# A residual block on eight NeuronCores: the difference of two products kept in the third PSUM bank

## The chip, the cores and the metric

The kernel runs on one Trainium2 chip, on eight cores at once, with no traffic between the cores. Each core works through its own program with five engines: TensorE (PE in the profile; PEld is its weight load), VectorE (DVE), ScalarE (ACT), GpSimd (POOL) and SyncE (SP). The engines run side by side, each through its own queue in order, and wait for one another by semaphores. The metric is the device time of the slowest core in microseconds (us), the median of three runs.

## The reference

One layer of an encoder trunk over four sequences of 2048 tokens, width 2048, float32:

```python
h = rmsnorm(x, norm1_g)
b_a, c_a, v_a, v_b, g_a, g_b = split(h @ w_in)              # 1024 x4, 2048 x2
u = causal_depthwise_conv(c_a * v_a, conv_w, conv_b)        # 3 taps
y_a = (b_a * u) @ w_a_out
y_b = einsum("bsgc,gcd->bsgd", multiscale_pool(v_b), w_pool) * pool_scale
merged = sigmoid(g_a + gb_a) * y_a + sigmoid(g_b + gb_b) * y_b
x = x + merged @ w_o
x = x + swiglu(rmsnorm(x, norm2_g), w_ffn_gate, w_ffn_up, w_ffn_down)   # d_ff 5632
return rmsnorm(x, final_g)
```

## The kernel before

Each core takes 1024 tokens, kept transposed: features on the 128 partitions, two halves of 512 tokens on the free axis. Almost all large matrix products are done by a Strassen scheme: a 2x2 block product with seven block products, here P0 to P6, in place of eight. One **group** makes two output tiles of 128 features for both token halves, that is four results of 128x512, in three PSUM banks X, Y and Z. Two sets of three banks are used in turn (`parity`, L522; `par` is the set, and `tS`, `tD`, `tE` are three scratch tiles in SBUF for each set). Each product is eight matmuls of 128x128 by 128x512 in bf16 (four in the down projection).

`PSPEC` (L493) lists the seven products in the order in which TensorE does them, with the bank, the weight operand, the moving operand, and whether the bank is begun anew. P0 begins X, P1 begins Y, P2 begins Z, then P3 adds to X, P4 to Y, P5 to Z and P6 to X. After P3, bank X holds the second half of the first output tile (C12); after P4, Y holds the first half of the second tile (C21). The other two results need sums with what the banks held earlier. `common` (L527) has those: after P0 ScalarE copies X to `tS`; after P1 VectorE makes `tD` = Y - `tS`; after P2 VectorE makes `tS` = Z + `tD`; after P4 VectorE makes `tS` = `tS` - Y. After P5, `c11` (L538) makes Z + `tD`, the first half of the first tile; after P6, `c22` (L542) makes X + `tS`, the second half of the second tile. A product that adds to a bank has to wait until the earlier reader of that bank is through: P3 for the copy of X, P4 for `tD`, P5 for `tS` = Z + `tD`, P6 for the reader of C12 in X.

`run_group` (L507) writes the order. At step s it emits product s, then the list `urg[s - 1]`, which holds what reads the result of product s - 1, then a share of the background work: `pump` takes from `queue` the length of the queue divided by the steps that are left, rounded up, so that five entries in a group of seven steps go at steps 0 to 4, one at each, and nine go two, two, one, one and so on. What reads P6 is the `carry`, emitted after P0 of the next group. `prep` (L466) puts the five weight sums of the next unit into the queue, each a VectorE addition of 128x1024 bf16. In the feed-forward groups `sums_later` (L1169) adds four sums of activations after every second group and one after the others. So what VectorE does between two readers of PSUM is set by these lists and not by the hardware.

The stages, by units: a start with plain products, then ten groups of the convolution and pooling branch (units 6 to 15, loop at L864, kinds cv, vb and b), 16 gate groups (L965; plain products of the two mixers stand between P1 and P5), eight groups of the output projection with the residual sum (wo, L1056), a plain stretch after the second norm, then the feed-forward (L1208): 40 groups of gate and up projections (ff) and, for four of the five chunks of hidden features, eight groups of down projection (dn, two to a unit, four units to a chunk), whose four results are added to the residual. The last chunk and the first go through plain products.

In a cv group the `carry` ends with `conv_tail` (L579): a scaling on ScalarE, then two VectorE additions of 128x1024 f32 put at the head of the queue. In the residual groups (wo and dn), `residual` (L1018) adds each piece to `x1v` by itself: four additions on VectorE straight from the banks, and two on GpSimd, of `tD` after P2 and of the final `tS` after P4. In wo, `stat_hooks` (L1043) adds squares on ScalarE and sums of squares on GpSimd. Each unit's weights come by one DMA, issued on GpSimd's queue.

## Time and profile before

| what | value |
|---|---|
| median of 3 runs | 1492.33 us (1492.06 to 1493.19) |
| profiled execution, span of the slowest core | 1491.0 us |
| spans of the eight cores | 1485.5 to 1491.0 us |
| TensorE busy | 1427.2 us, 96% |
| VectorE busy | 1077.1 us, 72% |
| ScalarE busy | 289.7 us, 19% |
| GpSimd busy | 275.7 us, 18% |
| chain that ended last | TensorE 85%, VectorE 5%, issue 5% |

The profiled execution is told by its span, from the first to the last instruction of its slowest core; its own time outside that span is not given, and the median of the runs lies 1.3 us above the span. The busy share of TensorE is modelled (a matmul is shown for 0.38 us, while the next starts 0.216 us after it), so what TensorE loses is read from the starts of its matmuls, and from the idle time that the timeline gives in brackets with the engine that ended it. `arena` is the SBUF store in which all tiles lie, `ps` the eight PSUM banks; line 397 is the helper of all two-operand operations and line 416 the matmul of the seven-product groups.

### The profile page before, as it was taken

To read this page: it belongs to the slowest core of one execution; us is meant where nothing else is said; L and a number is where in the kernel's file an instruction comes from. 1 tells how busy PE (TensorE), PEld (TensorE's weight loads), DVE (VectorE), ACT (ScalarE), POOL (GpSimd) and SP (SyncE) were. 2 spreads that over 40 slices of the span, in tenths; PEclk is the share of its full clock that TensorE was granted. 3 is DMA by queue.
4 is the path that set the end of the run, shared out by engine and by line. 5 is a ranking of instruction groups with operands and counts; after the bars stand their busy time and mean duration, and the time that the engine had idled before them with its cause. 6 is when DMAs were issued, how large, how long until landed. Compare 5 with 4: busy or idle time off the path is not lost.

```text
span 1491.0 us, 19797 instructions; the slowest of 8 cores (1485.5 to 1491.0 us)
## 1 busy us (share of the span) xinstructions
PE 1427.2 (96%) x6727; PEld 645.6 (43%) x6862; DVE 1077.1 (72%) x1674; ACT 289.7 (19%) x474; POOL 275.7 (18%) x287
## 2 busy tenths in 40 slices
PE   8999999999999999999999999999999999999993
PEld 3444444444444444444444344434443444344441
DVE  4877788666677678476767976797679766976444
ACT  4521111122122223330011011101111111011143
POOL 0200000000000046520000420042004200420075
PEclk9999999999999999999999999999999999999996
DMA  9835426345544495534444444444444444444425
GB/s 235 166 64 91 78 52 103 66 76 85 95 79 83 75 264 116 92 57 85 85 85 85 85 85 85 85 85 86 85 85 85 81 89 86 82 79 91 87 55 201
DMA packets 26162, 143.04 MB, mean 96 GB/s; under 512 B 3024, under 2 KB 3280, under 8 KB 11472
## 3 DMA queue, kind: packets, MB, share of 16 engines
q0 software_dynamic: 17568, 116.40, 44.4%
q1 hardware_dynamic: 8496, 25.37, 5.0%
q8 instruction: 56, 0.92, 0.2%
q14 instruction: 42, 0.34, 0.1%
HBM read 249.77 MB, written 8.39 MB: 173 GB/s over the span
## 4 chain that ended last, share of the span: by engine, by line
PE 85%; DVE 5%; issue 5%; POOL 1%; ACT 1%; DMA 1%; POOLq 0%; DVEq 0%; SPq 0%; ACTq 0%
PE ps L416 72%; PE ps L624 8%; DVE arena L397 4%; PE ps L1274 2%; PE ps L1189 2%; POOL arena L397 1%; PE ps L571 1%; DMA arena<-x_t 1%; ACT arena L407 1%; DVE arena L403 1%; PE ps L595 0%; ACT ps L407 0%; ACT L407 0%; DVEq L193 0%; POOLq L251 0%
## 5 line engine op out<-in xcount | busy, mean ns | idle before, releaser
L416 PE MATMUL ps<-arena 128*128 128x512 bf16 x5250 | 1163.6, 380 | 31.3 <-DVE arena L397 24.0
L416 PEld LDWEIGHTS ps<-arena 128*128 128x128 bf16 x5360 | 521.4, 98 | 670.4 <-issue 57.4
L397 DVE TENSOR_TENSOR arena<-ps,arena 128x512 f32<-128x512 f32 (+2 forms) x660 | 451.2, 699 | 259.6 <-PE ps L416 186.5
L397 DVE TENSOR_TENSOR arena<-arena 128x1024 bf16<-128x1024 bf16 (+6 forms) x721 | 489.3, 710 | 17.6 <-ACT arena L407 7.6
L397 POOL TENSOR_TENSOR arena<-arena 128x512 f32<-128x512 f32 (+1 forms) x161 | 210.0, 1317 | 221.7 <-DVE arena L397 162.4
L437 POOL DMA_DIRECT2D arena<-wpack x105 | 57.0, 543 | 809.9 <-PE ps L416 527.9
L400 ACT COPY arena<-ps 128x512 f32<-128x512 f32 (+1 forms) x134 | 74.1, 560 | 432.1 <-PE ps L416 352.1
L624 PE MATMUL ps<-arena 128*128 128x512 bf16 x624 | 139.8, 379 | 1.7 <-POOL arena L397 0.5
L407 ACT ACTIVATE arena<-arena 128x512 f32<-128x512 f32 (+1 forms) x139 | 85.5, 625 | 243.9 <-DVE arena L397 202.7
L397 DVE TENSOR_TENSOR arena<-arena,ps 128x512 f32<-128x512 f32 x106 | 72.5, 684 | 77.8 <-PE ps L416 77.8
L624 PEld LDWEIGHTS ps<-arena 128*128 128x128 bf16 x640 | 62.3, 98 | 79.9 <-issue 8.1
L407 ACT ACTIVATE arena<-arena,prm 128x512 f32<-128x512 f32 (+2 forms) x94 | 69.8, 754 | 97.0 <-DVE arena L397 85.7
L407 ACT ACTIVATE arena<-ps 128x512 f32<-128x512 f32 x50 | 29.7, 597 | 207.0 <-PE ps L416 185.8
L403 DVE SCALAR_TENSOR_TENSOR arena<-arena,prm,ps 128x512 bf16<-128x512 f32 (+1 forms) x72 | 49.0, 740 | 27.4 <-ACT ps L407 19.2
L1274 PE MATMUL ps<-arena 128*128 128x512 bf16 x251 | 55.2, 379 | 0.3
L407 ACT ACTIVATE arena<-ps,prm 128x512 f32<-128x512 f32 x32 | 22.0, 687 | 160.2 <-PE ps L416 101.1
L446 POOL DMA_DIRECT2D arena<-wpack x16 | 8.5, 530 | 173.9 <-PE ps L416 173.9
L1274 PEld LDWEIGHTS ps<-arena 128*128 128x128 bf16 x256 | 25.1, 98 | 30.5 <-issue 0.6
L571 PE MATMUL ps<-arena,ones 128*128 128x512 f32 (+1 forms) x42 | 23.0, 667 | 8.5 <-DVE arena L397 3.9
L403 DVE SCALAR_TENSOR_TENSOR arena<-arena,prm 128x1024 f32<-128x1024 f32 (+1 forms) x20 | 21.2, 1070 | 10.6 <-ACT arena L407 8.3
L1189 PE MATMUL ps<-arena 128*128 128x512 bf16 x125 | 27.6, 379 | 0.2
L403 DVE SCALAR_TENSOR_TENSOR arena<-ps,prm,arena 128x512 f32<-128x512 f32 x32 | 23.8, 743 | 0.0
(28 smaller groups left out, 104.2 us busy)
## 6 DMA issues: line engine op xcount, KB each, us to landing
arena<-wpack POOLq DMA_DIRECT2D x106, 1024.0 KB, 9.4
arena<-x_t SPq DMA_DIRECT2D x8, 1024.0 KB, 15.0
arena<-x_t SPq DMA_DIRECT2D x16, 512.0 KB, 14.9
out<-arena SPq DMA_DIRECT2D x32, 256.0 KB, 2.9
arena<-wpack POOLq DMA_DIRECT2D x16, 320.0 KB, 4.1
arena<-x_t SPq DMA_DIRECT2D x1, 128.0 KB, 2.6
prm<-sparams SPq DMA_DIRECT2D x1, 64.0 KB, 2.8
pos_sb<-pos SPq DMA_DIRECT2D x1, 8.0 KB, 12.0
```

The source lines that it names most:

```text
L397: em.op(eng, lambda e: e.tensor_tensor(out=out, in0=a, in1=b, op=op), reads, writes)
L400: em.op("act", lambda e: e.copy(out=out, in_=a), reads, writes)
L403: em.op(eng, lambda e: e.scalar_tensor_tensor(out=out, in0=a, scalar=s, in1=b, op0=op0, op1=op1), reads, writes)
L407: em.op("act", lambda e: e.activation(out=out, in_=a, func=f, **kw), reads, writes)
L416: ins = e.matmul(out, lhs(k), rhs(k), start=(start and k == 0), stop=(k == n - 1), skip_group_check=True)
L437: em.op("pool", lambda e: e.dma_start(out=ba(RAW[rsl(n)], sz), in_=wpack[:, off:off + sz]), writes=list(rawq(n).values()), sem=s_slot[rsl( ...
L446: em.op("pool", lambda e: e.dma_start(out=exb[j % 2], in_=wpack[:, off:off + sz]), writes=[r_ex[j % 2]], sem=s_ex[j % 2], inc=16)
L571: em.op("pe", lambda e: e.matmul(out, ones[:, :], rhs, start=start, stop=stop, skip_group_check=True), [R["ones"]] + reads, writes)
L624: ins = e.matmul(bank(B), q[w + ("1" if k < 8 else "2")][:, k % 8, :], mv(k), start=(k == 0), stop=(k == 15), skip_group_check=True)
L1189: ins = e.matmul(bank(B + h), w[:, e_, k % 2, g, k // 2, :], actv(slots[k // 2], "%d%d" % (k % 2 + 1, h + 1)), start=(k == 0), stop=(k == ...
L1274: ins = e.matmul(bank(B), w[:, k, :], actv(slots[k // 2], op), start=(k == 0), stop=(k == 7), skip_group_check=True)
```

## The change

The order of the products and the sums on the way are changed. The old P3 becomes P2 and the old P2 becomes P3, and the latter no longer begins bank Z: VectorE writes Y - `tS` into bank Z ahead of it, and P3 and P5 accumulate on that. ScalarE then copies Z to `tS` after P3 (before, VectorE made it by an addition), VectorE still subtracts Y from it after P4, and after P5 bank Z itself is the first half of the first tile, so `c11` is gone: its readers take the bank. C12 in X is ready after P2 instead of P3. In `residual` the GpSimd addition of `tD` is gone with it. In the vb groups ScalarE now copies out Z, in the cv groups too.

Below, P0 to P6 are products by their place in the order, before or after as said. The diff, without the cv, vb and b kinds, which follow the same pattern:

```diff
@@ -490,7 +490,7 @@
                 for _ in range(min(n, len(queue))):
                     queue.popleft()()
 
-            PSPEC = [(0, "s5", "22", True), (1, "22", "s4", True), (2, "s1", "s1", True), (0, "11", "s3", False),
+            PSPEC = [(0, "s5", "22", True), (1, "22", "s4", True), (0, "11", "s3", False), (2, "s1", "s1", False),
                      (1, "s2", "11", False), (2, "s7", "s7", False), (0, "s6", "s6", False)]
 
             def products(n, k0, nk, banks, mv, mr):
...
@@ -528,16 +528,12 @@
                 X, Y, Z = bk
                 return {
                     0: [lambda: acopy(tS[par], bank(X), [r_bank[X]], [r_tS[par]])],
-                    1: [lambda: tt(tD[par], bank(Y), tS[par], ALU.subtract, [r_bank[Y], r_tS[par]], [r_tD[par]])],
-                    2: [lambda: tt(tS[par], bank(Z), tD[par], ALU.add, [r_bank[Z], r_tD[par]], [r_tS[par]])],
-                    3: [],
+                    1: [lambda: tt(bank(Z), bank(Y), tS[par], ALU.subtract, [r_bank[Y], r_tS[par]], [r_bank[Z]])],
+                    2: [],
+                    3: [lambda: acopy(tS[par], bank(Z), [r_bank[Z]], [r_tS[par]])],
                     4: [lambda: tt(tS[par], tS[par], bank(Y), ALU.subtract, [r_tS[par], r_bank[Y]], [r_tS[par]])],
                     5: [], 6: [],
                 }
-
-            def c11(par, Z, dst=None, rdst=None):
-                dst, rdst = (tD[par], r_tD[par]) if dst is None else (dst, rdst)
-                return lambda: tt(dst, bank(Z), tD[par], ALU.add, [r_bank[Z], r_tD[par]], [rdst])
 
             def c22(par, X, dst=None, rdst=None):
                 dst, rdst = (tS[par], r_tS[par]) if dst is None else (dst, rdst)
...
@@ -969,13 +964,12 @@
                 prods = products(n, 0, 8, bk, hv, hr)
                 urg = common(par, bk)
                 prep(n + 1)
-                urg[3].append(lambda X=X, par=par, j=j: func(tE[par], bank(X), AF.Sigmoid, [r_bank[X], R["prm"]],
+                urg[2].append(lambda X=X, par=par, j=j: func(tE[par], bank(X), AF.Sigmoid, [r_bank[X], R["prm"]],
                                                              [r_tE[par]], bias=PW(j)))
                 urg[4].append(lambda Y=Y, par=par, j=j: func(gtB[par], bank(Y), AF.Sigmoid, [r_bank[Y], R["prm"]],
                                                              [r_gB[par]], bias=PW(16 + j)))
-                urg[5].append(c11(par, Z))
-                urg[5].append(lambda par=par, j=j: func(tD[par], tD[par], AF.Sigmoid, [r_tD[par], R["prm"]],
-                                                        [r_tD[par]], bias=PW(j)))
+                urg[5].append(lambda Z=Z, par=par, j=j: func(tD[par], bank(Z), AF.Sigmoid, [r_bank[Z], R["prm"]],
+                                                             [r_tD[par]], bias=PW(j)))
                 urg[6].append(c22(par, X))
                 urg[6].append(lambda par=par, j=j: func(tS[par], tS[par], AF.Sigmoid, [r_tS[par], R["prm"]],
                                                         [r_tS[par]], bias=PW(16 + j)))
...
@@ -1018,8 +1012,7 @@
             def residual(par, bk, j):
                 X, Y, Z = bk
                 urg = common(par, bk)
-                urg[2].append(addx(0, j, tD[par], [r_tD[par]], "pool"))
-                urg[3].append(addx(1, j, bank(X), [r_bank[X]]))
+                urg[2].append(addx(1, j, bank(X), [r_bank[X]]))
                 urg[4].append(addx(0, j + 8, bank(Y), [r_bank[Y]]))
                 urg[4].append(addx(1, j + 8, tS[par], [r_tS[par]], "pool"))
                 urg[5].append(addx(0, j, bank(Z), [r_bank[Z]]))
...
@@ -1219,9 +1212,8 @@
                     urg = common(par, bk)
                     o1, o2 = ("21", "22") if odd else ("11", "12")
                     ra = r_act[slot]
-                    urg[3].append(lambda X=X, par=par: func(tE[par], bank(X), AF.Silu, [r_bank[X]], [r_tE[par]]))
-                    urg[5].append(c11(par, Z))
-                    urg[5].append(lambda par=par: func(tD[par], tD[par], AF.Silu, [r_tD[par]], [r_tD[par]]))
+                    urg[2].append(lambda X=X, par=par: func(tE[par], bank(X), AF.Silu, [r_bank[X]], [r_tE[par]]))
+                    urg[5].append(lambda Z=Z, par=par: func(tD[par], bank(Z), AF.Silu, [r_bank[Z]], [r_tD[par]]))
                     urg[6].append(c22(par, X))
                     urg[6].append(lambda par=par, Y=Y, d=actv(slot, o1), r=ra[o1]: tt(
                         d, bank(Y), tD[par], ALU.mult, [r_bank[Y], r_tD[par]], [r]))
```

What each engine's queue then holds is shown at three places. In all of them sm1 is ScalarE's semaphore, sm2 VectorE's, sm3 TensorE's, sm4 GpSimd's, sm65 to sm67 those of the weight loads; 128x1024 are weight sums.

VectorE, in a feed-forward group that follows one with four sums, from the carry of the group ahead (three operations) to the subtraction of Y; before:

```order
L397 TENSOR_TENSOR arena<-ps,arena 128x512 [waits sm3,sm2]
L397 TENSOR_TENSOR arena<-ps,arena 128x512 [waits sm1]
L397 TENSOR_TENSOR arena<-arena 128x512 [waits sm2]
L397 TENSOR_TENSOR arena<-arena 128x1024 [waits sm67]
L397 TENSOR_TENSOR arena<-arena 128x1024 x2
L397 TENSOR_TENSOR arena<-arena 128x1024 [waits sm2]
L397 TENSOR_TENSOR arena<-ps,arena 128x512 [waits sm3,sm1]
L397 TENSOR_TENSOR arena<-arena 128x1024 [waits sm2]
L397 TENSOR_TENSOR arena<-ps,arena 128x512 [waits sm3,sm2]
L397 TENSOR_TENSOR arena<-arena 128x512 x2
L397 TENSOR_TENSOR arena<-arena,ps 128x512 [waits sm2,sm3]
```

and in the changed kernel:

```order
L397 TENSOR_TENSOR arena<-ps,arena 128x512 [waits sm3,sm2]
L397 TENSOR_TENSOR arena<-ps,arena 128x512 [waits sm1]
L397 TENSOR_TENSOR arena<-arena 128x512 [waits sm2]
L397 TENSOR_TENSOR arena<-arena 128x1024 [waits sm67]
L397 TENSOR_TENSOR arena<-arena 128x1024 x2
L397 TENSOR_TENSOR arena<-arena 128x1024 [waits sm2]
L397 TENSOR_TENSOR ps<-ps,arena 128x512 [waits sm3,sm1]
L397 TENSOR_TENSOR arena<-arena 128x1024 [waits sm2]
L397 TENSOR_TENSOR arena<-arena 128x512 x2
L397 TENSOR_TENSOR arena<-arena,ps 128x512 [waits sm1,sm3,sm2]
```

The difference Y - `tS` keeps its place behind the same seven operations and writes to `ps` instead of `arena`; the addition of Z is gone, and the subtraction of Y waits for ScalarE too.

VectorE, in the first of the two dn groups of a unit, from the carry to the subtraction of Y; before:

```order
L397 TENSOR_TENSOR arena<-ps,arena 128x512 [waits sm3,sm4] x2
L397 TENSOR_TENSOR arena<-arena 128x1024 [waits sm66]
L397 TENSOR_TENSOR arena<-arena 128x1024
L397 TENSOR_TENSOR arena<-ps,arena 128x512 [waits sm3,sm1]
L397 TENSOR_TENSOR arena<-arena 128x1024
L397 TENSOR_TENSOR arena<-ps,arena 128x512 [waits sm3,sm2]
L397 TENSOR_TENSOR arena<-arena 128x1024
L397 TENSOR_TENSOR arena<-ps,arena 128x512 [waits sm3]
L397 TENSOR_TENSOR arena<-arena 128x1024 [waits sm2]
L397 TENSOR_TENSOR arena<-arena,ps 128x512 [waits sm2,sm3]
```

and in the changed kernel:

```order
L397 TENSOR_TENSOR arena<-ps,arena 128x512 [waits sm3,sm4]
L397 TENSOR_TENSOR arena<-arena 128x1024 [waits sm66]
L397 TENSOR_TENSOR arena<-arena 128x1024
L397 TENSOR_TENSOR ps<-ps,arena 128x512 [waits sm3,sm1]
L397 TENSOR_TENSOR arena<-arena 128x1024
L397 TENSOR_TENSOR arena<-ps,arena 128x512 [waits sm3]
L397 TENSOR_TENSOR arena<-arena 128x1024 [waits sm2] x2
L397 TENSOR_TENSOR arena<-arena,ps 128x512 [waits sm1,sm3]
```

Here too the write into `ps` stands behind the carry and two weight sums, where `tD` stood, and one addition is gone behind it.

TensorE, in a dn group (products of four matmuls, the last run goes on into the next group); before, the waits stand ahead of P3, P4, P5 and P6:

```order
L416 MATMUL ps<-arena 128x512 [waits sm1]
L416 MATMUL ps<-arena 128x512 x3
L416 MATMUL ps<-arena 128x512 [waits sm2]
L416 MATMUL ps<-arena 128x512 x3
L416 MATMUL ps<-arena 128x512 [waits sm2]
L416 MATMUL ps<-arena 128x512 x3
L416 MATMUL ps<-arena 128x512 [waits sm2]
L416 MATMUL ps<-arena 128x512 x7
```

and in the changed kernel ahead of P2, P3, P5 and P6:

```order
L416 MATMUL ps<-arena 128x512 [waits sm1]
L416 MATMUL ps<-arena 128x512 x3
L416 MATMUL ps<-arena 128x512 [waits sm2]
L416 MATMUL ps<-arena 128x512 x7
L416 MATMUL ps<-arena 128x512 [waits sm1]
L416 MATMUL ps<-arena 128x512 x3
L416 MATMUL ps<-arena 128x512 [waits sm2]
L416 MATMUL ps<-arena 128x512 x7
```

The wait for ScalarE's copy of X moved from P3 to P2, the wait for VectorE's difference from P4 to P3, and P5 waits for ScalarE's copy of Z instead of VectorE's addition.

## Rows read from the trace of the kernel before

**Rows 1.** The head of the page.

```profile
span 1491.0 us, 19797 instructions; the slowest of 8 cores (1485.5 to 1491.0 us)
```

**Rows 2.** Waits: engine, waited-for engine, us in total, times, longest.

```profile
PE ps L416 <- DVE arena L397: 24.0, 32, 3.4
```

**Rows 3.** TensorE's timeline: start, us, what, count, idle before and releaser.

```profile
122.26 7.07 PE L416 MATMUL ps<-arena 128*128 128x512 bf16 x31
...
131.08 17.48 PE L416 MATMUL ps<-arena 128*128 128x512 bf16 x78 [1.75 <-DVE arena L397]
...
175.00 24.38 PE L416 MATMUL ps<-arena 128*128 128x512 bf16 x110
...
262.49 2.72 PE L416 MATMUL ps<-arena 128*128 128x512 bf16 x6 [3.37 <-DVE arena L397]
...
622.57 7.07 PE L624 MATMUL ps<-arena 128*128 128x512 bf16 x31
...
821.64 1.02 PE L416 MATMUL ps<-arena 128*128 128x512 bf16 x4 [0.56 <-DVE arena L397]
...
851.24 12.52 PE L416 MATMUL ps<-arena 128*128 128x512 bf16 x55 [0.65 <-DVE arena L397]
...
864.41 107.21 PE L416 MATMUL ps<-arena 128*128 128x512 bf16 x486 [0.66 <-DVE arena L397]
...
972.18 1.02 PE L416 MATMUL ps<-arena 128*128 128x512 bf16 x4 [0.56 <-DVE arena L397]
```

**Rows 4.** Groups by line and form: count, busy us, mean ns, idle us before.

```profile
L416 PE MATMUL ps<-arena 128*128 128x512 bf16 x5250 | 1163.6, 380 | 31.3 <-DVE arena L397 24.0 <-issue 0.2
...
L407 ACT ACTIVATE ps<-ps 128x512 f32<-128x512 f32 x12 | 6.9, 582 | 16.1 <-PE ps L571 15.6
```

**Rows 5.** Timeline of two ff groups, ScalarE (ACT) and VectorE (DVE).

```profile
771.10 0.59 ACT L400 COPY arena<-ps 128x512 f32<-128x512 f32 x1 [2.02 <-PE ps L416]
...
774.64 0.69 DVE L397 TENSOR_TENSOR arena<-ps,arena 128x512 f32<-128x512 f32 x1 [0.44 <-PE ps L416]
...
783.19 0.59 ACT L400 COPY arena<-ps 128x512 f32<-128x512 f32 x1 [2.02 <-PE ps L416]
...
785.76 0.68 DVE L397 TENSOR_TENSOR arena<-ps,arena 128x512 f32<-128x512 f32 x1
```

**Rows 6.** VectorE's timeline in groups vb1 and vb2.

```profile
130.25 0.68 DVE L397 TENSOR_TENSOR arena<-ps,arena 128x512 f32<-128x512 f32 x1
...
178.04 2.67 DVE L403 SCALAR_TENSOR_TENSOR arena<-arena,prm 128x1024 f32<-128x1024 f32 x2 [1.44 <-ACT arena L407]
180.63 0.68 DVE L397 TENSOR_TENSOR arena<-ps,arena 128x512 f32<-128x512 f32 x1
```

**Rows 7.** Stretches: busy us (count) by engine, TensorE's granted clock, DMA share, GB/s.

```profile
122.00:136.00 14.00, 12.20 (x71) 5.57 (x69) 13.04 (x16) 3.38 (x7) 1.06 (x2) 1.00 0.67 117
...
263.00:269.00 6.00, 5.78 (x16) 2.11 (x16) 3.75 (x7) 0.69 (x1) 0.00 (x0) 0.54 0.01 3
```

**Rows 8.** Timeline in the wo groups: VectorE, GpSimd (POOL), ScalarE.

```profile
538.57 4.01 DVE L397 TENSOR_TENSOR arena<-arena 128x1024 bf16<-128x1024 bf16 x2
...
538.92 2.50 POOL L397 TENSOR_TENSOR arena<-arena 128x512 f32<-128x512 f32 x2
...
568.06 0.68 DVE L397 TENSOR_TENSOR arena<-ps,arena 128x512 f32<-128x512 f32 x1
...
577.77 0.57 ACT L400 COPY arena<-ps 128x512 f32<-128x512 f32 x1
```

**Rows 9.** Timeline of VectorE and ScalarE at the start of a dn unit.

```profile
858.90 0.69 DVE L397 TENSOR_TENSOR arena<-ps,arena 128x512 f32<-128x512 f32 x1 [0.33 <-POOL arena L397]
...
859.37 0.59 ACT L400 COPY arena<-ps 128x512 f32<-128x512 f32 x1 [5.46 <-PE ps L416]
...
859.51 1.28 DVE L397 TENSOR_TENSOR arena<-arena 128x1024 bf16<-128x1024 bf16 x2
860.71 0.68 DVE L397 TENSOR_TENSOR arena<-ps,arena 128x512 f32<-128x512 f32 x1
```

More of the change, by code:

```diff
@@ L874, in program @@
                     urg[0].append(lambda s=s: halo_cv(6 + s, s))
-                    urg[3].append(lambda X=X, par=par: acopy(tE[par], bank(X), [r_bank[X]], [r_tE[par]]))
-                    urg[5].append(c11(par, Z))
+                    urg[2].append(lambda X=X, par=par: acopy(tE[par], bank(X), [r_bank[X]], [r_tE[par]]))
+                    urg[5].append(lambda Z=Z, par=par: acopy(tD[par], bank(Z), [r_bank[Z]], [r_tD[par]]))
                     urg[6] += [c22(par, X),
@@ L884, in program @@
                     j0, j1 = 2 * idx, 2 * idx + 1
-                    urg[3].append(lambda X=X, j0=j0: tt(bu[:, j0, 512:1024], bank(X), R3[0][:, 512:1024], ALU.mult,
+                    urg[2].append(lambda X=X, j0=j0: tt(bu[:, j0, 512:1024], bank(X), R3[0][:, 512:1024], ALU.mult,
                                                         [r_bank[X], r_R3[0]], [R["bu"]]))
@@ L888, in program @@
                                                         [r_bank[Y], r_R3[1]], [R["bu"]]))
-                    urg[5].append(c11(par, Z))
-                    urg[5].append(lambda par=par, j0=j0: tt(bu[:, j0, 0:512], tD[par], R3[0][:, 0:512], ALU.mult,
-                                                            [r_tD[par], r_R3[0]], [R["bu"]]))
+                    urg[5].append(lambda Z=Z, j0=j0: tt(bu[:, j0, 0:512], bank(Z), R3[0][:, 0:512], ALU.mult,
+                                                        [r_bank[Z], r_R3[0]], [R["bu"]]))
                     urg[6].append(c22(par, X))
@@ L899, in program @@
                                                         [r_V[s]]))
-                    urg[3].append(lambda X=X: acopy(V1[0][:, 528:1040], bank(X), [r_bank[X]], [r_V[0]]))
+                    urg[2].append(lambda X=X: acopy(V1[0][:, 528:1040], bank(X), [r_bank[X]], [r_V[0]]))
                     urg[4].append(lambda Y=Y: acopy(V1[1][:, 16:528], bank(Y), [r_bank[Y]], [r_V[1]]))
-                    urg[5].append(c11(par, Z, V1[0][:, 16:528], r_V[0]))
+                    urg[5].append(lambda Z=Z: acopy(V1[0][:, 16:528], bank(Z), [r_bank[Z]], [r_V[0]]))
                     urg[6].append(c22(par, X, V1[1][:, 528:1040], r_V[1]))
@@ L975, in program @@
                                                              [r_gB[par]], bias=PW(16 + j)))
-                urg[5].append(c11(par, Z))
-                urg[5].append(lambda par=par, j=j: func(tD[par], tD[par], AF.Sigmoid, [r_tD[par], R["prm"]],
-                                                        [r_tD[par]], bias=PW(j)))
+                urg[5].append(lambda Z=Z, par=par, j=j: func(tD[par], bank(Z), AF.Sigmoid, [r_bank[Z], R["prm"]],
+                                                             [r_tD[par]], bias=PW(j)))
                 urg[6].append(c22(par, X))
@@ L1221, in program @@
                     ra = r_act[slot]
-                    urg[3].append(lambda X=X, par=par: func(tE[par], bank(X), AF.Silu, [r_bank[X]], [r_tE[par]]))
-                    urg[5].append(c11(par, Z))
-                    urg[5].append(lambda par=par: func(tD[par], tD[par], AF.Silu, [r_tD[par]], [r_tD[par]]))
+                    urg[2].append(lambda X=X, par=par: func(tE[par], bank(X), AF.Silu, [r_bank[X]], [r_tE[par]]))
+                    urg[5].append(lambda Z=Z, par=par: func(tD[par], bank(Z), AF.Silu, [r_bank[Z]], [r_tD[par]]))
                     urg[6].append(c22(par, X))
```

## The prediction

> **What bounds the kernel now.** I read the waits first, then TensorE's timeline, then the other engines around each loss. The profiled span is 1491.0 us [rows 1]. TensorE waits for VectorE 32 times, 24.0 us in all, and for hardly anything else inside the seven-product groups [rows 2]. The bracketed idle understates the loss, because a matmul is shown for 0.38 us [rows 4] while the next starts 0.216 us after it; so I count starts. In the feed-forward, one chunk lasts from 821.64 to 972.18, 150.5 us [rows 3]; its eight ff groups of 56 matmuls and eight dn groups of 28 need 672 x 0.2157 = 145.0. That is 5.6 us lost per chunk, 22 us over four, all in the dn groups. One dn unit lasts from 851.24 to 864.41, 13.17 us against 56 x 0.2157 = 12.08 [rows 3]: 1.09 lost. Three large waits stand in the convolution stage, of which 131.08 and 262.49 are shown [rows 3]. Elsewhere TensorE runs without gaps, so there a lighter VectorE gains nothing: the change can only win in the late places, and can lose wherever a new wait is not covered.
>
> **What the change takes away.** VectorE loses one operation in each of 106 groups and `c11` in 66 of them: 172 operations, 0.6 us each when they run one behind the other (859.51 to 860.71 holds two [rows 9]), so some 103 us of its queue. GpSimd loses 40 additions. ScalarE gains about a copy of 0.59 us per group [rows 5], which lies beside other work except where stated below.
>
> **What it adds: three tighter waits.** Products of eight matmuls last 1.73 us, those of four 0.86 us. Before, each reader of a bank had two products of cover until the next product into that bank; now three of them have one.
> P2 waits for the copy of X (P0's result), with P1 between.
> P3 waits for VectorE's write into Z, which needs P1's result, with P2 between. The same difference, at the same place in VectorE's queue, was needed for P4 before. So TensorE needs it one product earlier, and whatever stands ahead of it in the queue is now in the way.
> P5 waits for the copy of Z, with P4 between.
> TensorE starts 0.15 us after VectorE's end (130.25 + 0.68 = 130.93, start at 131.08 [rows 3, 6]).
>
> **Convolution stage.** Group vb1 starts at 122.26 [rows 3], so P3 is due 24 matmuls later, at 127.44, and P4 at 129.17. The difference ends at 130.93 [rows 6]. Before, P4 waited 1.91; now P3 waits until 131.08, 3.64: net +1.7.
> After a cv group the carry holds two long additions, 178.04 to 180.71, ahead of the difference at 180.63 [rows 6]. With the start at 175.00 [rows 3] P3 is due at 180.18 but released at 181.31 + 0.15 = 181.46: 1.28 late, where P4, due at 181.90, was not held. There are four such groups with the same two additions; their exact places differ by up to 0.2 us, so I take 1.2 each: +4.8.
> At 262.49 (idle 3.37 [rows 3]) and at the third large wait the difference ends a chain in which VectorE never rests for over a group. There two removed operations, 1.2 to 1.5 us, make it earlier, and P3 is due 1.73 earlier: about even, +0.2 together.
> Sum +6.7, bounds +6 and +7.5.
>
> **The clock.** Where TensorE had been idle for 3.37 us its granted clock was 0.54 over the next stretch, 263 to 269 [rows 3, 7], about half of it on the 1.2 GHz level: 16 matmuls instead of 28, so 2.6 us lost. After the 1.75 us of idle at 131.08 it stayed at 1.00 [rows 3, 7]. The new wait in vb1 leaves TensorE idle for some 3.5 us, so I take a fall there: +2, bounds 0 and +2.6.
> The Trainium skill, "TensorE: Matmul & The Clock Gate", Part 1, says that the engine is by default at half rate and that only activity holds it at full rate; by that, the fall comes with the idle stretch and not with the change itself, and the two rows agree.
>
> **Feed-forward ff groups.** In an unhurried group ScalarE's copy starts at 771.10, and P2's result is read at 774.64 [rows 5]. P3's first matmul stands 0.33 before that read (back by a handover of 0.17 and a matmul of 0.38 [rows 4], forward by one start of 0.22), so at 774.31: 3.21 after the copy. In a group that follows four activation sums the copy starts at 783.19, P3 is due at 786.40, and the difference runs from 785.76 to 786.44 [rows 5], released at 786.59: 0.19 late. These are the groups after an odd one: four per chunk, four chunks, 16 x 0.19 = +3.0. The others have one sum less at each of the first two steps and are covered; so are P2 and P5 with 1.73 us of cover. Bounds +2.5 and +4.5 (the write 0.1 us dearer).
>
> **Gate groups.** Ten matmuls of the mixers stand between P1 and P3: the write is covered, 0.
>
> **Output projection (wo).** Counting back from 622.57 [rows 3] in groups of 12.08, the fourth group starts at about 561.9 and P3 is due at 567.0; the difference ends at 568.74 [rows 8], so the release is 1.9 late. It is late because two weight sums take 4.01 us beside two GpSimd additions of 2.50 [rows 8], where two take 1.28 alone [rows 9]. In the fifth group (start 574.1) ScalarE copies X at 577.77 for 0.57 [rows 8], released at 578.5, where P2 is due at 577.5: 1.0. Over the seven later groups I find 0.5, 1.1, 1.9, 1.0, 1.0, 1.0 and 0.6 as they stand, 7 us. But each group loses a GpSimd addition and a VectorE one, which lets the final `tS` and all behind it come some 1.2 us earlier after the first groups. I take +3, bounds 0 and +7.
> The Trainium skill, "SBUF — State Buffer", Who interferes with whom, has a VectorE operation with two SBUF inputs and a GpSimd operation that reads SBUF shut each other out for the whole instruction. The stretched weight sums agree; by that rule alone each removed GpSimd addition would give its whole length back, and the wo term would be 0.
>
> **Down projection (dn).** In a unit's first group P0 starts at 858.14 (851.24 plus 32 matmuls [rows 3]). The copy of X, 859.37 plus 0.59, releases P2 at 860.10, due at 859.87: 0.23. The difference, behind the carry at 858.90 and two weight sums, runs to 861.39 [rows 9]: P3 at 861.54, due at 860.73. That is 0.8. P5 waits as P2 does, 0.23. Since the carry comes about 0.2 earlier after a slower group, I take 0.85 for the first group. The second has no weight sums: 0.23 for P2, under 0.1 for P3, 0.23 for P5, 0.5. Unit 1.35 against 1.09: 16 x 0.26 = +4. Bounds -1 (a handover to ScalarE shorter by 0.1 at four places) and +7 (the write 0.1 dearer in each of 32 groups).
> What a write into PSUM costs VectorE is not in the trace. ScalarE's rows from PSUM into PSUM take 582 ns [rows 4], its copies out 0.59 us [rows 5], so I take no difference; 0.1 us more is the far bound.
>
> **Sum.** 6.7 + 2 + 3 + 0 + 3 + 4 = 18.7, so a span of 1509.7 us. The median lies 1.33 above the profiled span (1492.33 against 1491.0 [rows 1]): **1511 us**.
>
> **Rivals.**
> *The relief wins (faster).* VectorE sheds 103 us, and where it is the bound each removed operation might let the next difference come in time for P3. Then dn keeps only the 0.23 of the copies, twice per group, 32 x 0.46 = 15 of its 22 us (-7); the two long chains lose 1.4 each (-2.8); and the clock stays up behind the second (-2.6). That gives 1480. It decides where VectorE reaches the write 1.3 us earlier after cv groups and 0.6 earlier in dn. Against it: the queue holds the same operations ahead of the write within the group, and the chain restarts at a carry that waits for TensorE or GpSimd. 6%.
> *It cancels.* wo at 0, dn at -1, half of the ff and convolution terms hidden by the lighter queue: 1492 to 1495. 4%.
> *The clock holds in vb1.* All else as forecast: 1509. 25%.
> *The relief reaches wo and dn but not the rest.* wo 0, dn -1, clock as forecast: 1492.3 + 6.7 + 2 + 3 - 1 = 1503. 15%.
> *The write is dear.* 0.1 us more at each of 16 ff, 32 dn and six convolution groups, +5.4, and wo at its full 7: 1520. 10%.
> The forecast itself: 40%.
>
> **How the numbers follow.** A measurement of this kernel can tell about 0.2%, 3 us, from no change. Low end: 6 + 0 + 2.5 + 0 - 1 = 7.5, 1500. High end: 7.5 + 2.6 + 4.5 + 7 + 7 = 28.6, 1521. That holds all the slower cases, 90%, of which I leave a tenth outside for what is not counted. Faster 6%, same 4%, slower 90%.
>
> **What would show it.** After: TensorE's waits for VectorE well above 24 us, and waits for ScalarE, which had none, in dn and wo. A start of P3 in vb1 near 131.1, followed by a stretch at half clock. Waits of 1.1 to 1.3 us on VectorE in the four groups after cv. A dn unit of 13.4 us instead of 13.17. VectorE's busy time down by over 100 us without gain. I would be wrong if the write stood earlier against P3 than the difference stood, or if dn units fell below 13.0 us.

## The result, and the profile after

The changed kernel takes 1516.34 us (1515.21 to 1516.35), the kernel before 1492.19 us beside it: 1.0159 times as long, with a 95% interval of 1.0142 to 1.0176. The prediction was 1511 us, slower, in a range of 1500 to 1521. Runs in which the cores of one die show a lower clock than the others are left out of all times (here one of four, 1586.36 us).

First the head, the busy times and two groups of the page of after, and then its waits (engine, line, waited-for engine: us in total, times, longest):

```profile
span 1514.8 us, 19775 instructions; the slowest of 8 cores (1508.4 to 1514.8 us)
...
PE 1451.1 (96%) x6862; PEld 639.3 (42%) x6862; DVE 959.6 (63%) x1502; ACT 353.1 (23%) x587; POOL 217.5 (14%) x247
...
L416 PE MATMUL ps<-arena 128*128 128x512 bf16 x5360 | 1187.0, 381 | 31.9 <-DVE ps L397 27.6
```

```profile
PE ps L416 <- DVE ps L397: 27.6, 32, 3.6
PE ps L416 <- DVE arena L397: 2.5, 2, 2.0
```

Against [rows 2], the releaser has another name: TensorE now waits for VectorE's operation into `ps`, the write into Z. The totals, 24.0 and 30.1 us, hide most of the change, since a wait under 0.16 us doesn't show as idle (a matmul of 0.38 us against a start every 0.216). So I count starts again, and split the span by stages. Each figure is the sum, over the groups of a stage, of a group's median over the six cores whose matmul records are complete in that trace.

| Stage | before, us | after, us | difference | term of the sum |
|---|---|---|---|---|
| convolution groups and the first gate group | 146.99 | 157.43 | +10.4 | +6.7 and the clock +2 |
| other gate groups | 246.05 | 246.05 | 0 | 0 |
| wo | 96.97 | 101.49 | +4.5 | +3 |
| first ff group, behind the plain stage | 12.09 | 12.89 | +0.8 | none |
| ff groups | 471.39 | 475.02 | +3.6 | +3 |
| dn groups | 215.00 | 219.44 | +4.4 | +4 |

What stands ahead of vb1 (+0.3) and behind dn (-0.4) makes up the rest. In vb1 of after, the timeline of VectorE and that of TensorE (start, us, line, operation, count, idle before and releaser):

```profile
125.07 3.49 DVE L397 TENSOR_TENSOR arena<-arena 128x2048 bf16<-128x2048 bf16 x3
128.47 2.67 DVE L403 SCALAR_TENSOR_TENSOR arena<-arena,prm 128x1024 f32<-128x1024 f32 x2
131.06 0.69 DVE L397 TENSOR_TENSOR ps<-ps,arena 128x512 f32<-128x512 f32 x1
```

```profile
127.62 0.81 PE L416 MATMUL ps<-arena 128*128 128x512 bf16 x3
131.90 8.33 PE L416 MATMUL ps<-arena 128*128 128x512 bf16 x25 [3.47 <-DVE ps L397]
```

Five background operations, 6 us long, stand ahead of the write. It ends at 131.75, and P3 starts 0.15 later, 3.6 us late. 25 matmuls then take 8.33 us where 5.5 would do, because the clock fell. Granted clock in four stretches, one behind each large wait (busy us and count by engine, then PEclk, DMA share, GB/s), first on core 5, then vb1 on core 4:

```profile
131.00:138.00 7.00, 6.10 (x16) 2.24 (x17) 2.54 (x5) 0.59 (x1) 0.00 (x0) 0.53 0.88 143
215.00:221.00 6.00, 5.35 (x17) 2.12 (x18) 2.30 (x4) 0.59 (x1) 0.00 (x0) 0.72 0.75 135
273.00:280.00 7.00, 6.14 (x21) 2.48 (x22) 4.59 (x9) 0.59 (x1) 0.00 (x0) 0.76 0.01 2
535.00:541.00 6.00, 5.31 (x17) 2.12 (x18) 3.08 (x7) 0.59 (x1) 0.00 (x0) 0.72 0.93 195
```

```profile
131.00:138.50 7.50, 6.11 (x29) 2.83 (x30) 4.93 (x8) 1.75 (x3) 0.00 (x0) 1.00 0.91 144
```

Part of each of the four stretches on core 5 lies on the 1.2 GHz level. Core 4 had the same wait in vb1 and kept its clock. All four falls came together on cores 0, 1 and 5, which end at 1512.0, 1511.5 and 1514.8 us; core 4, which has only the third, ends at 1509.1. On core 5 the fall in vb1 cost the most: vb1 takes 18.5 us there, 17.4 on cores 1 to 3, and 15.7 on core 4.

In a dn unit of after (VectorE, then TensorE):

```profile
1002.37 0.69 DVE L397 TENSOR_TENSOR arena<-ps,arena 128x512 f32<-128x512 f32 x1 [0.62 <-POOL arena L397]
1002.98 1.28 DVE L397 TENSOR_TENSOR arena<-arena 128x1024 bf16<-128x1024 bf16 x2
1004.18 0.69 DVE L397 TENSOR_TENSOR ps<-ps,arena 128x512 f32<-128x512 f32 x1
```

```profile
1005.02 13.08 PE L416 MATMUL ps<-arena 128*128 128x512 bf16 x56 [0.67 <-DVE ps L397]
1018.47 1.89 PE L416 MATMUL ps<-arena 128*128 128x512 bf16 x8 [0.37 <-DVE ps L397]
```

A unit lasts from 1005.02 to 1018.47, 13.45 us against 13.17 [rows 3]. Two weight sums stand between the carry and the write, as in [rows 9].

### The profile page after: what moved, and what is told of

Read it like the earlier page. It is cut to its first block, busy times and chain, and to the rows that moved or that the text cites. A ratio compares the mean times of both kernels' runs of the same rounds, so it can differ in the third digit from the quotient of the medians.

```text
span 1514.8 us, 19775 instructions; the slowest of 8 cores (1508.4 to 1514.8 us)
## 1 busy us (share of the span) xinstructions
PE 1451.1 (96%) x6862; PEld 639.3 (42%) x6862; DVE 959.6 (63%) x1502; ACT 353.1 (23%) x587; POOL 217.5 (14%) x247
## 4 chain that ended last, share of the span: by engine, by line
PE 79%; DVE 7%; issue 5%; DMA 3%; POOL 3%; ACT 2%; DVEq 0%; POOLq 0%; ACTq 0%; SPq 0%
PE ps L416 67%; PE ps L620 7%; DVE arena L397 5%; POOL arena L397 3%; PE ps L1266 2%; PE ps L1182 2%; DMA arena<-x_t 2%; DVE ps L397 1%; ACT arena L407 1%; DMA arena<-wpack 1%; PE ps L567 1%; DVE arena L403 1%; ACT ps L407 0%; PE ps L591 0%; DVEq L193 0%
## 5 line engine op out<-in xcount | busy, mean ns | idle before, releaser
L397 DVE TENSOR_TENSOR arena<-arena 128x1024 bf16<-128x1024 bf16 (+8 forms) x718 | 469.3, 696 | 15.1 <-ACT arena L407 7.6
L397 DVE TENSOR_TENSOR arena<-ps,arena 128x512 f32<-128x512 f32 (+2 forms) x385 | 265.8, 709 | 244.3 <-PE ps L416 175.8
L400 ACT COPY arena<-ps 128x512 f32<-128x512 f32 (+1 forms) x247 | 140.4, 572 | 590.2 <-PE ps L416 496.8
L397 POOL TENSOR_TENSOR arena<-arena 128x512 f32<-128x512 f32 (+1 forms) x121 | 152.0, 1271 | 286.5 <-DVE arena L397 209.2
L407 ACT ACTIVATE arena<-ps 128x512 f32<-128x512 f32 x90 | 53.7, 598 | 247.9 <-PE ps L416 226.8
L397 DVE TENSOR_TENSOR ps<-ps,arena 128x512 f32<-128x512 f32 x106 | 73.8, 696 | 52.3 <-PE ps L416 52.3
L407 ACT ACTIVATE arena<-arena,prm 128x512 f32<-128x512 f32 (+2 forms) x78 | 58.3, 762 | 76.3 <-DVE arena L397 64.8
L407 ACT ACTIVATE arena<-arena 128x512 f32<-128x512 f32 (+1 forms) x99 | 60.1, 623 | 52.6 <-POOL arena L397 26.8
L403 DVE SCALAR_TENSOR_TENSOR arena<-arena,prm,ps 128x512 bf16<-128x512 f32 (+1 forms) x72 | 49.1, 740 | 25.9 <-ACT ps L407 18.3
L407 ACT ACTIVATE arena<-ps,prm 128x512 f32<-128x512 f32 x48 | 33.0, 687 | 135.4 <-PE ps L416 79.2
```

What stands on the lines that cost most here:

```text
L397: em.op(eng, lambda e: e.tensor_tensor(out=out, in0=a, in1=b, op=op), reads, writes)
L400: em.op("act", lambda e: e.copy(out=out, in_=a), reads, writes)
L403: em.op(eng, lambda e: e.scalar_tensor_tensor(out=out, in0=a, scalar=s, in1=b, op0=op0, op1=op1), reads, writes)
L407: em.op("act", lambda e: e.activation(out=out, in_=a, func=f, **kw), reads, writes)
```

## The experiments

The theory: the write into Z costs nothing by itself; it is late because of what is queued ahead of it, and in dn also because one product of 0.86 us doesn't cover a handover. The rival: the new order, the write or the copies cost by themselves, wherever they stand. "Lost" below is the time by which starts of products are late against 0.2157 us a matmul, summed over a stage on core 5; "after" is the changed kernel's own trace.

### The order of the products alone

```diff
-(0, "s5", "22", True), (1, "22", "s4", True), (2, "s1", "s1", True), (0, "11", "s3", False),
+(0, "s5", "22", True), (1, "22", "s4", True), (0, "11", "s3", False), (2, "s1", "s1", True),
...
-2: [lambda: tt(tS[par], bank(Z), tD[par], ALU.add, [r_bank[Z], r_tD[par]], [r_tS[par]])],
-3: [],
+2: [],
+3: [lambda: tt(tS[par], bank(Z), tD[par], ALU.add, [r_bank[Z], r_tD[par]], [r_tS[par]])],
```

> The kernel before with the new order of the seven products alone: s3 by X is third and s1 by s1 fourth, the latter still begins bank Z, the difference stays in SBUF and is still added on VectorE, one place later; the readers of X move up one place as in the changed kernel. Theory (the extra handover on the path is the cost, not the order): P3 starts a bank that nobody wrote, so no wait ahead of it in vb1, in the feed-forward groups or in wo; but VectorE's read of Z now has one product of cover ahead of P5 instead of two, and P2 waits for ScalarE's copy of X, which costs in the down projection's groups alone (4 contraction steps): about 0.2 at P2 and up to 1.0 at P5 per group, 32 groups, 6 to 38 us. 1498 to 1525 us, with waits ahead of P3 in vb1 under 0.5 us. Rival (the order is free, the accumulation on the written bank is all of the cost): 1490 to 1495 us.

1519.12 us, 1.0186 times before (1.017 to 1.0201): in the theory's range, far from the rival's. The stages: dn +21.4, wo +2.6, the three b groups +4.8, against cv6 -1.7 and g0 -1.3; ff 0, vb1 0. In dn TensorE loses 43.5 us instead of 21.7, 31.8 of them ahead of P5, about 1.0 a group, as the theory had it. VectorE there, in a unit of this run:

```profile
991.14 0.69 DVE L397 TENSOR_TENSOR arena<-ps,arena 128x512 f32<-128x512 f32 x1 [0.32 <-POOL arena L397]
991.75 1.28 DVE L397 TENSOR_TENSOR arena<-arena 128x1024 bf16<-128x1024 bf16 x2
992.95 0.69 DVE L397 TENSOR_TENSOR arena<-ps,arena 128x512 f32<-128x512 f32 x1
993.55 0.68 DVE L397 TENSOR_TENSOR arena<-arena 128x1024 bf16<-128x1024 bf16 x1
994.14 0.68 DVE L397 TENSOR_TENSOR arena<-ps,arena 128x512 f32<-128x512 f32 x1
994.75 1.16 DVE L397 TENSOR_TENSOR arena<-arena 128x1024 bf16<-128x1024 bf16 x1
995.83 0.68 DVE L397 TENSOR_TENSOR arena<-ps,arena 128x512 f32<-128x512 f32 x1
```

It has hardly a pause, and what P5 waits for (995.83) ends behind four weight sums. So the +4.4 of after in dn is a net of two large terms: the order costs 21 us there, and the write with its copy out, which takes one VectorE operation per group off that full queue, gives 17 back. The GpSimd addition of `tD` goes with it, and no run separates its part. In vb1 and ff the order is free: there the loss of after comes with the write and its place.

### Background work dealt later

The five weight sums of the next unit, and the pooling additions, are dealt over the seven places of a group, rounded up, so the first go ahead of the write. Rounded down, they go behind it:

```diff
-pump(-(-len(queue) // (7 - s + 7 * left)))
-for _ in range(-(-len(slow) // max(1, 7 * slowleft["n"] - s))):
+pump(len(queue) // (7 - s + 7 * left))
+for _ in range(len(slow) // max(1, 7 * slowleft["n"] - s)):
```

> The changed kernel with one thing altered: the background operations (the weight sums and the pooling tails) are dealt over the seven places of a group rounded down instead of up, so that they stand behind the write into Z in VectorE's queue and not ahead of it. The same instructions, the same copies on ScalarE, the same write into PSUM. Theory (the write is late because of what is queued ahead of it): the wait ahead of P3 falls from 3.8 to under 1.5 us in vb1 and the clock holds there, the 0.2 us goes in the 16 even feed-forward groups, 0.5 falls to 0.2 in the down projection's first groups, and wo gets back some 3 us: 1516.3 - 3.4 - 6 - 3 - 8 = 1496 us, 1488 to 1502. Rival (the write into PSUM and the copies on ScalarE cost by themselves, wherever they stand): 1512 to 1518 us.

> The kernel before with the same dealing of the background operations, rounded down. Theory (background work ahead of a step that TensorE waits for is what costs, in either kernel): the waits at cv6 and at the first gate group shrink, and part of the 1.35 us that each unit of the down projection loses goes: 1470 to 1488 us. Rival (the place of the background work matters only to the write into Z, which this kernel doesn't have): 1490 to 1494 us.

The changed kernel took 1508.47 us (1.0115, 1.01 to 1.013), the kernel before with the same edit 1504.17 us (1.0082, 1.0065 to 1.0099). Neither came out as the theory or the rival had it. In the changed kernel ff went back to 471.4, vb1 to 14.3 and wo to 98.3, as expected, but cv5, vb2, cv7 and vb3 rose by 1.5 to 2.8 us each. In cv7 (VectorE, then TensorE):

```profile
223.51 1.23 DVE L397 TENSOR_TENSOR arena<-arena 128x1037 f32<-128x1037 f32 x1
...
224.74 1.28 DVE L403 SCALAR_TENSOR_TENSOR arena<-arena,prm 128x1024 f32<-128x1024 f32 x1
225.93 1.23 DVE L397 TENSOR_TENSOR arena<-arena 128x1033 f32<-128x1033 f32 x1
227.08 0.69 DVE L397 TENSOR_TENSOR ps<-ps,arena 128x512 f32<-128x512 f32 x1
```

```profile
227.92 4.26 PE L416 MATMUL ps<-arena 128*128 128x512 bf16 x19 [3.21 <-DVE ps L397]
```

Two pooling additions (1037 and 1033 columns) that had been dealt earlier now stand ahead of this write. Rounding down didn't take the work away from the write; it moved it to the write of another group. In dn hardly anything moved, 218.9: the last sum of a unit fell just ahead of the next unit's write. In the kernel before the same four groups rose, by 1.3 to 5.0 us each, and wo and dn by 2.7 and 2.5, more than vb1, cv6 and g0 gave back (1.3, 2.1 and 1.3).

### Background work kept away from the write

```diff
+if s < 2 or s > 5:
+    continue
-pump(-(-len(queue) // (7 - s + 7 * left)))
-for _ in range(-(-len(slow) // max(1, 7 * slowleft["n"] - s))):
+pump(-(-len(queue) // (6 - s + 4 * left)))
+for _ in range(-(-len(slow) // max(1, 4 * slowleft["n"] - s + 2))):
```

> The changed kernel with the background operations dealt, rounded up as before, over the four places from the third product to the sixth alone, so that none stands ahead of the write into Z, and none is left for the end of the group, where the earlier run that only rounded down had put them. Theory (what is queued ahead of the write is the cost): the wait ahead of P3 falls from 0.78 to 0.18 us in the 16 groups of the down projection that have it (9.6 us), the 0.2 us goes in the 16 even feed-forward groups and 0.8 us in the first of them (4.4), wo gets back 3, the convolution up to 7: 1492 to 1499 us. Rival (what is held back is late for its own reader in the convolution, as when it was rounded down): 1503 to 1512 us.

1484.96 us (0.9948, 0.9933 to 0.9963): 31 us less than the changed kernel, by the dealing alone, and faster than the kernel before. That is below even the theory's range: the convolution groups and the first gate group fall from 157.4 to 141.2 us, 16 where 7 was expected, since the waits at cv6 and g0 shrank too and the clock no longer fell in vb1 and cv6. wo falls to 97.5, ff to 471.4, dn to 213.4. Outside dn three waits ahead of a write stay: 0.5 us in cv7, 2.5 in g0 and 0.8 in the first ff group. vb1 of this run, VectorE and TensorE:

```profile
124.84 2.35 DVE L397 TENSOR_TENSOR arena<-arena 128x2048 bf16<-128x2048 bf16 x2
127.77 0.70 DVE L397 TENSOR_TENSOR ps<-ps,arena 128x512 f32<-128x512 f32 x1 [0.57 <-PE ps L416]
128.38 2.35 DVE L397 TENSOR_TENSOR arena<-arena 128x2048 bf16<-128x2048 bf16 x2
130.65 2.67 DVE L403 SCALAR_TENSOR_TENSOR arena<-arena,prm 128x1024 f32<-128x1024 f32 x2
```

```profile
123.98 24.35 PE L416 MATMUL ps<-arena 128*128 128x512 bf16 x112
```

The two long operations stand behind the write now, VectorE even waits for TensorE ahead of it, and 112 matmuls run without a gap. The same write, the same copies and the same order cost nothing here, in vb1. In dn 20.1 us are still lost: 5.2 ahead of P2 and 5.7 ahead of P5, as in after, which are the copies of X and Z with one product of cover (0.16 and 0.18 us, 32 times each), and 9.4 of 15.5 ahead of P3.

### Does that gain need the change?

The same edit of the dealing in the kernel before:

> The kernel before with the background operations dealt over the four places from the third product to the sixth, as in the run of the changed kernel that came out at 1485.0 us. It tells whether that gain needs the change. Theory (in the convolution, background work ahead of urgent steps costs either kernel; in the down projection VectorE is full in the kernel before: 79 operations in the 53.8 us of a chunk, one per 0.68 us, so no dealing helps there): the waits at vb1, cv6 and the first gate group go (1.9 + 2.1 + 2.6), the down projection stays at 212 to 217 us: 1484 to 1488 us, the same as the changed kernel with this dealing. Rival (the down projection's waits are due to the place of the sums, not to VectorE's rate): 1470 to 1480 us.

1494.65 us (1.0, 0.9962 to 1.0037): no gain, and outside both ranges. The theory was half right. vb1, cv6 and g0 fell by 1.9, 2.1 and 4.1 us, but cv7 and b3 rose by 1.8 and 2.2, wo by 1.9 and dn by 5.5. One chunk's dn groups in the kernel before, in this run, in after and in the run above (columns as in the stretches above; VectorE is the third):

```profile
966.01:1019.85 53.84, 49.95 (x225) 21.18 (x224) 50.64 (x79) 4.69 (x8) 23.11 (x20) 1.00 0.44 79
```

```profile
963.55:1018.80 55.25, 50.42 (x225) 20.95 (x224) 52.62 (x79) 4.69 (x8) 24.15 (x20) 1.00 0.43 77
```

```profile
987.08:1042.07 54.99, 52.05 (x225) 20.18 (x224) 44.46 (x71) 9.38 (x16) 11.76 (x12) 1.00 0.42 77
```

```profile
962.46:1016.08 53.62, 52.07 (x225) 20.18 (x224) 46.05 (x71) 9.38 (x16) 11.76 (x12) 1.00 0.46 79
```

VectorE is busy for 50.6 of 53.8 us in the old form and for 44.5 of 55.0 in the new. The old form is held there in the main by VectorE's rate, and neither dealing helped; the new form has more room, and is held by its handovers and what is queued ahead of them.

### Handovers: two products exchanged

```diff
-(1, "s2", "11", False), (2, "s7", "s7", False), (0, "s6", "s6", False)]
+(1, "s2", "11", False), (0, "s6", "s6", False), (2, "s7", "s7", False)]
...
+urg[5], urg[6] = urg[6][:1], urg[5] + urg[6][1:]
```

> The changed kernel with its last two products exchanged: s6 by s6 into X is sixth, s7 by s7 into Z last, and with them the operations that read the two finished banks. ScalarE's copy out of Z then has two products of cover ahead of the next product into Z instead of one. Theory (in the down projection each handover with one product of 0.86 us as cover shows a wait): the 0.18 us ahead of P5 goes in all 32 groups, 32 x 0.18 = 5.7: 1516.3 - 5.7 = 1510.6 us, 1508 to 1513. Rival (the wait only moves to the next step, or ScalarE's last copy is late for the next group): 1515 to 1520 us.

1515.97 us (1.0159, 1.0143 to 1.0174): the rival. The loss ahead of P5 did go, from 5.7 to 0, but that ahead of P3 rose from 15.5 to 25.9, and dn from 219.4 to 224.4. That the whole time stayed is chance: the convolution groups and the first gate group came out some 4 us shorter, and why stays open. A dn unit of this run:

```profile
995.79 1.26 POOL L397 TENSOR_TENSOR arena<-arena 128x512 f32<-128x512 f32 x1 [5.42 <-DVE arena L397]
...
997.15 1.29 DVE L397 TENSOR_TENSOR arena<-ps,arena 128x512 f32<-128x512 f32 x2 [1.20 <-PE ps L416]
...
998.36 1.28 DVE L397 TENSOR_TENSOR arena<-arena 128x1024 bf16<-128x1024 bf16 x2
999.56 0.69 DVE L397 TENSOR_TENSOR ps<-ps,arena 128x512 f32<-128x512 f32 x1
```

The addition that moved up adds to the row that GpSimd is still adding to until 997.05. It waits for that at the head of VectorE's queue (the view names the TensorE operation, but the product whose bank it reads had ended some 0.9 us before that one), and both final additions then run behind the group's end, ahead of the next write.

### Handovers: groups overlapped

In dn the first two products of the next group are issued between P4 and P5 of this one, so that each handover has two to four products of cover:

```diff
+for i in range(8):
+    seq += [(i, 2), (i, 3), (i, 4)] + ([(i + 1, 0), (i + 1, 1)] if i < 7 else []) + [(i, 5), (i, 6)]
```

First in the changed kernel with its own dealing elsewhere, and then in the kernel before, with the change's form in dn alone:

> The changed kernel with the down projection's groups overlapped: the first two products of the next group are issued between the fifth and the sixth product of this one, so that every handover (copy of X, write into Z, copy out of Z) has two to four products of cover. The instructions are the same. Theory (there VectorE is not full, 63% busy in the down projection, and TensorE waits for handovers alone): the 26 us that the 32 groups lose fall to some 3: 1516.3 - 23 = 1493 us, 1490 to 1499. Rival (VectorE's rate sets the pace of a unit: 17 operations of 0.61 us and its waits for GpSimd): not under 1508 us.

> The kernel before everywhere but in the down projection's groups, which have the change's form (order, write into Z, ScalarE's copy, VectorE's adds) and the overlap of the run above. Theory: the 21.6 us that these groups lose in the kernel before fall to some 3, and nothing else moves: 1491.7 - 18.5 = 1473 us, 1470 to 1478, faster than both kernels. Rival (VectorE's rate sets the pace): 1485 to 1492 us.

1497.64 us (1.0037, 1.0025 to 1.005) and 1478.40 us (0.9904, 0.9887 to 0.992). dn takes 201.8 and 201.5 us; 32 groups of 28 matmuls at 0.2157 need 193.3. The first lies in the theory's range, the second 0.4 us above it. Some 8 us are still lost in dn instead of 3: weight sums still stood ahead of the second group's write, and P3 lost 0.45 us there in three of four units, 5.4 us in all. That VectorE has room in dn was right, but less than expected: 63% is its share of the whole span, while in dn of after it is 44.5 of 55.0 us, 81%.

Then the overlap with the weight sums at five fixed places away from the write, and the dealing of the run at 1484.96 us in all other groups, in the old form and in the new:

> The kernel before with that dealing and with the down projection's groups overlapped (two products of the next group ahead of the sixth product of this one; five fixed places for the weight sums), in the old form with its difference in SBUF. Theory (VectorE is full there): 79 operations at 0.61 us and some 12 waits of 0.33 us for GpSimd are 52 us a chunk against 53.8, so the down projection stays over 205 us: 1476 to 1486 us. Rival (handovers alone bound it, VectorE has room): the same as the next run.

> The changed kernel with the same dealing and the same overlap. Theory (the write into Z and ScalarE's copy take 8 operations per chunk off VectorE, 71 for 79, 43 to 47 us of the 48.4 us that TensorE's products need; the handovers are covered by two to four products): the down projection falls from 213.4 to some 197 us: 1485.0 - 16.5 = 1468.5 us, 1466 to 1474, faster than the kernel before and than the run before this one. Rival (the overlap gains no more than the 12 us that it gained without the dealing): 1473 to 1478 us.

1480.10 us (1479.37 to 1480.55) and 1466.50 us (1465.41 to 1467.98). Against the kernel before the ratios are 0.988, with an interval of 0.9742 to 1.0017, and 0.9794, with 0.9713 to 0.9874; the two runs shared a chip and lie 13.6 us apart. dn takes 205.4 and 195.6 us. One chunk of each, and TensorE over the chunk of the second:

```profile
961.45:1012.89 51.44, 49.28 (x225) 21.44 (x224) 50.99 (x78) 4.70 (x8) 21.14 (x19) 1.00 0.46 82
```

```profile
954.34:1003.25 48.91, 48.78 (x225) 21.73 (x224) 46.43 (x71) 9.39 (x16) 11.69 (x12) 1.00 0.48 87
```

```profile
953.69 56.63 PE L416 MATMUL ps<-arena 128*128 128x512 bf16 x259
```

In the old form VectorE is busy for 50.99 of 51.44 us, so only fewer or shorter operations there could make it much shorter. This tells the two apart: a chunk's products need 48.3 us, the old form took 53.8; the overlap, with the sums at fixed places, took 2.4 of the 5.5 us lost, and 3.1 stay with VectorE's rate. In the new form TensorE runs 259 matmuls without an idle row. This is the fastest version, 26 us under the kernel before. The old form's gain isn't clear of no change by its interval. The two forms differ in the order, the write, the copies and GpSimd's additions together, so the 9.8 us between them in dn are the form's as a whole.

| | old form | new form |
|---|---|---|
| dealing as it was | 1492 | 1516 |
| rounded down | 1504 | 1508 |
| third to sixth place only | 1495 | 1485 |
| the same, dn overlapped | 1480 | 1467 |

### The clock

```diff
+extra = {2: lambda n=n: fill(n, 16 if n == 6 else 10)} if n in (6, 12) else None
-carry = run_group(prods, urg, carry)
+carry = run_group(prods, urg, carry, extra=extra)
```

> The changed kernel with matmuls that compute nothing needed put between P2 and P3 in vb1 (16) and in cv6 (10), into a bank that no one uses there, to keep TensorE busy while it waits for the write into Z. Theory (each of these two waits makes the clock fall on most cores, and the fall costs 1.3 to 2.8 us beside the wait): granted clock 1.00 behind both waits on every core, and the time falls by 2 to 4.5 us, to 1512 to 1514 us, since the filler of 3.5 and 2.2 us hides in waits of 3.8 and 2.3. Rival (the slow matmuls behind the wait are slow for another reason, or the filler delays P3 by as much as the clock gives): 1516 to 1518 us.

1512.56 us (1.0138, 1.0121 to 1.0155), 3.8 less than the changed kernel. Behind the two waits, core 5:

```profile
130.66:137.66 7.00, 7.00 (x33) 3.23 (x34) 3.54 (x6) 1.76 (x3) 0.53 (x1) 1.00 0.60 94
211.62:217.62 6.00, 6.00 (x29) 2.72 (x29) 2.33 (x4) 1.15 (x2) 0.53 (x1) 1.00 0.58 86
```

From P3 on 33 matmuls start within 7 us, at a clock of 1.00, where after took 8.33 us for 25. P3 came no earlier (8.82 us behind the group's start in vb1, in both), but vb1 is 2.8 us and cv6 1.7 us shorter on this core, and on no core did the clock fall at either place. So the waits cost twice there: by themselves, and by the slow stretch behind them.

## Why the prediction was right

It was right in sign and, to 5 us, in size, and its main steps held: P3 is one product tighter, and background work ahead of the write decides. VectorE's busy time fell by 117.5 us (1077.1 to 959.6) without gain, as it said. The clock and wo came out larger, and in wo and dn the sum came near for reasons that were only partly its own. By its terms:

- **Convolution, +6.7.** vb1's wait was 3.63 us for a forecast 3.64 (the clock times differ from [rows 3] because this core starts the group later). The four groups after a cv group cost 1.3 each for 1.2. cv6 and g0 cost more than the +0.2, by the clock. Where it didn't fall the stage comes out at the forecast: cv6 +0.2 (14.34 us on cores 3 and 4, against 14.15), vb1 +1.7 on core 4.
- **Clock, +2.** It was taken for vb1 alone, where it cost 2.8 us on core 5 and 1.4 to 1.7 on cores 1, 2, 3 and 7. cv6's new wait of 2.26 us made it fall too, on four cores (0, 1, 2 and 5), for 1.7 us, while the kernel before waited 2.07 there and kept its clock on every core. The first wo group's wait of 2.13 us, which the kernel before has as well, made it fall on cores 0, 1, 3 and 5 in after, and on 1, 2 and 3 before. That the clock falls behind an idle stretch, the Trainium skill's "TensorE: Matmul & The Clock Gate", Part 1, says too, and the filler shows it here. What the prediction missed is that the slowest core is one on which several of these falls add up, more of them than before. By the stages above this is about half of the 5 us; the first ff group (0.8), wo, ff and dn make up the rest. One reading of the working was off: a mean of 0.54 [rows 7] puts nearly the whole stretch on the 1.2 GHz level, not about half of it; the price of 2.6 us was counted from matmuls and doesn't hang on it.
- **ff, +3.** 15 x 0.21 and 0.56 once, 3.7 on core 5. The first ff group, +0.8, was left out: four additions of 128x2048 fill VectorE's queue from 698.15 until the write starts, at 701.62, and P3 waits 0.8.
- **wo, +3; +4.5 came.** A late write of 1.1 us came once, where 1.9 was forecast for the fourth group, and 0.5 in five others; the wait for ScalarE at P2, forecast as 1.0 in the fifth, was not. That is 3.6; the rest is the clock in the first. Of the 7 us found as the rows stood about half was given back, by GpSimd's removed additions or by VectorE's, which no run separates. By the rule of the Trainium skill's "SBUF — State Buffer", Who interferes with whom, as the prediction worked it out, each GpSimd addition removed would have given its length back and made this term 0; it stayed at 3.6.
- **dn, +4; +4.4 came, for a reason half seen.** The unit is 13.45 us, as forecast, with 0.18 us ahead of P2 and of P5 for 0.23. But the prediction read the 22 us lost there before as waits, where VectorE's rate was the larger part: busy for 50.6 of 53.8 us, and 3.1 of 5.5 us a chunk stay when the groups overlap. That the order alone costs 21 us there and the relief gives 17 back was not in the working, which took the queue as it stood and so came out at the net.
- **The write's price.** Taken at no difference, and none was found (last section).

The rival "the relief wins", 1480 us at 6%, stated its own condition: it decides where VectorE reaches the write 1.3 us earlier after cv groups and 0.6 in dn. The dealing that kept the background away brought it there after the cv groups (0 to 0.5 us late instead of 1.2), and in dn for 6 of the 15.5 us ahead of P3, and the time was 1485. The form was sound; its place in the queue was not. The rival "it cancels" adds up to some 1496 us by its own terms, not to 1492 to 1495.

## What to carry to other kernels

An operation that moves onto the path needs its place in its queue as much as its cover: before asking what it costs, read what stands ahead of it there, and move that background work behind it. Where an engine is full the number of operations counts, and where it has room the handovers do; a change that trades one for the other pays once the background is out of its way (1485 against 1492 us), and pays most when the handovers are covered too, here by products of the next group (1467). Moving background work only later is no cure if it comes to stand ahead of the next urgent step.

## What the runs showed of the hardware

In this kernel a write of VectorE into a PSUM bank costs, within 8 ns, as much as one into SBUF, and TensorE accumulates on it at its usual pace. The groups of VectorE's operations in after by form (count, busy us, mean ns):

```profile
L397 DVE TENSOR_TENSOR arena<-ps,arena 128x512 f32<-128x512 f32 x310 | 209.4, 688 | 225.6 <-PE ps L416 175.8 <-PE ps L1266 26.5 <-POOL arena L397 13.5
L397 DVE TENSOR_TENSOR ps<-ps,arena 128x512 f32<-128x512 f32 x106 | 73.8, 696 | 52.3 <-PE ps L416 52.3
```

696 ns against 688, and 0.15 us from the end of the write (131.75) to the first matmul on it (131.90). The pace is read from starts, since a matmul's shown length is modelled: 259 matmuls, those on written banks among them, run without an idle row above. Whether the clock falls behind a wait is not settled by the wait: 3.63 us made it fall on seven cores and not on the eighth, 2.26 us on four of eight. Why these and not the others stays open.
